# A hybrid decoder layer on eight cores: queue order, side work and the turning of MLP rows

**Profile.** How to read it: one execution, slowest core, us unless ns; L and a number is a source line. 1 busy time by engine, 2 the same in 40 slices (tenths; PEclk the granted TensorE clock), 3 DMA queues, 4 the chain that set the end, 5 groups by cost and what they waited for, 6 DMA issues and landing times.

```text
span 1111.0 us, 17862 instructions; the slowest of 8 cores (1104.1 to 1111.0 us)
## 1 busy us (share of the span) xinstructions
PE 1036.3 (93%) x5490; PEld 501.3 (45%) x5490; DVE 619.3 (56%) x969; ACT 534.2 (48%) x709; POOL 156.8 (14%) x193
## 2 busy tenths in 40 slices
PE   4977999999899999899889999999999999999995
PEld 2443545454444454575334444444444444444442
DVE  2665456325431335686953646565656565656587
ACT  5533456566766668567894652222222222222243
POOL 1111033002300201654431210000000000000023
PEclk9997999999999999999899999999999999999999
DMA  8986344224412213433384222222222222222024
GB/s 281 298 231 183 96 132 130 93 69 133 128 34 54 62 48 101 138 91 96 97 278 157 95 77 65 89 68 84 73 80 77 75 79 74 84 69 76 1 118 186
DMA packets 58090, 122.23 MB, mean 110 GB/s; under 512 B 7152, under 2 KB 24176, under 8 KB 57456
## 3 DMA queue, kind: packets, MB, share of 16 engines
q1 hardware_dynamic: 57712, 121.05, 34.9%
q10 hardware_dynamic: 288, 0.06, 0.0%
HBM read 103.65 MB, written 17.37 MB: 109 GB/s over the span
## 4 chain that ended last, share of the span: by engine, by line
PE 78%; DVE 6%; issue 5%; ACT 4%; DMA 3%; SPq 2%; POOL 1%; DVEq 0%; ACTq 0%; POOLq 0%
PE ps_JB L749 19%; PE ps_SA L768 18%; PE ps_JB L644 9%; PE ps_SA L583 9%; PE ps_OB L606 7%; PE ps_SA L725 4%; PE ps_JB L639 3%; ACT sb_BIG L858 2%; PE ps_JB L606 2%; DMA sb_BIG<-x_loc 1%; DVE sb_BIG L1287 1%; PE ps_TB L617 1%; PE ps_JB L681 1%; PE ps_JB L682 1%; DMA sb_BIG<-wtap 1%
## 5 line engine op out<-in xcount | busy, mean ns | idle before, releaser
L858 ACT ACTIVATE sb_BIG<-ps_SA 128x1024 bf16<-128x1024 f32 (+1 forms) x288 | 278.7, 998 | 93.3 <-PE ps_SA L583 67.5
L768 PE MATMUL ps_SA<-sb_BIG 128*128 128x512 bf16 x1024 | 227.6, 379 | 3.6 <-DVE sb_BIG L1287 1.8
L749 PE MATMUL ps_JB<-sb_BIG 128*128 128x512 bf16 x1024 | 227.0, 379 | 0.9 <-ACT sb_BIG L901 0.9
L901 ACT ACTIVATE sb_BIG<-ps_JB 128x512 f32<-128x512 f32 x128 | 76.1, 596 | 299.3 <-PE ps_JB L749 298.2
L583 PE MATMUL ps_SA<-sb_BIG 80*128 80x512 bf16 (+3 forms) x640 | 177.2, 358 | 24.1 <-ACT sb_BIG L858 12.3
L1287 DVE TENSOR_TENSOR sb_BIG<-ps_SA,sb_BIG 128x1024 f32<-128x1024 f32 x128 | 156.7, 1224 | 53.3 <-PE ps_SA L768 53.1
L768 PEld LDWEIGHTS ps_SA<-sb_BIG 128*128 128x128 bf16 x1024 | 96.7, 98 | 129.0 <-issue 23.4
L749 PEld LDWEIGHTS ps_JB<-sb_BIG 128*128 128x128 bf16 x1024 | 100.0, 98 | 121.6 <-issue 1.8
L1237 DVE TENSOR_TENSOR sb_BIG<-sb_BIG 128x512 bf16<-128x512 f32 x128 | 88.4, 692 | 116.6 <-ACT sb_BIG L901 116.5
L606 PE MATMUL ps_OB<-sb_BIG 128*128 128x512 bf16 (+3 forms) x512 | 133.4, 351 | 8.4 <-DVE sb_BIG L1191 8.1
L644 PE MATMUL ps_JB<-sb_BIG 128*128 128x512 bf16 x544 | 136.4, 385 | 0.0
(11 more groups left out here) (135 smaller groups left out, 963.2 us busy)
## 6 DMA issues: line engine op xcount, KB each, us to landing
sb_BIG<-w_m SPq DMA_DIRECT2D x32, 1024.0 KB, 5.2
sb_BIG<-x_loc SPq DMA_DIRECT2D x48, 512.0 KB, 5.6
sb_BIG<-w_in SPq DMA_DIRECT2D x10, 1024.0 KB, 14.1
y<-sb_BIG SPq DMA_DIRECT2D x15, 512.0 KB, 2.7
sb_BIG<-r_scratch SPq DMA_DIRECT2D x16, 256.0 KB, 4.2
sb_BIG<-k_scratch SPq DMA_DIRECT2D x8, 512.0 KB, 4.7
sb_BIG<-wtap SPq DMA_DIRECT2D x8, 512.0 KB, 6.0
sb_BIG<-w_out SPq DMA_DIRECT2D x8, 512.0 KB, 5.4
```

The lines of the kernel that those rows point to most:

```text
L749: ins = pe.matmul(JB[ft % 2][:], lhsT=W1B[fb % 2][:, k, ft * 128:(ft + 1) * 128], rhs=HN[:, k, 512 * tc:512 * (tc + 1)], start=(k == 0), s ...
L768: ins = pe.matmul(SA[ti % 2][:, half * 512:(half + 1) * 512], lhsT=FF[:, ii % 2, ft, 128 * ti:128 * (ti + 1)], rhs=W2B[:, fb % 2, ft, half ...
L858: a_exp.on(act.activation(out=PTb[:, wi % 3, 0:w], in_=SA[wi % 2][:, 0:w], func=AF.Exp, scale=0.125))
L901: a_rl.on(act.activation(out=rl[:, ft % 2, :], in_=JB[ft % 2][:], func=AF.Relu))
```

**Timings so far.**

- time, median of 3 (lowest to highest): 1112.67 us (1111.48 to 1113.56)
- the profiled execution: time, span of the slowest core: 1112.53 us, 1111.0 us
- busy: TensorE, VectorE, ScalarE, GpSimd: 1036.3, 619.3, 534.2, 156.8 us
- TensorE busy in 70 to 80, 80 to 90, 90 to 100 us of the span: 8.70, 1.14, 9.48 us
- granted clock in these three: 1.00, 0.62, 0.69
- TensorE busy in 600 to 1080 us: 476.57 us

**Computes.**

```python
xn = rms_norm(x, g_mix_norm)                          # x: (4, 4096, 1024) f32
q, k, v, u = split(xn @ w_in, [512, 1024, 1536])      # 8 heads x 64; u has 1024 columns
q, k = partial_rope(q), partial_rope(k)
# MoBA: causal attention in the own block of 256 and in the 3 past blocks
# with the largest q . mean(k of the block)
attn = moba_attention(q, k, v)
a, gte = split(u + b_glu, 2)
h = a * sigmoid(gte)
conv = swish(layer_norm(causal_depthwise_conv31(h) + b_dw))
h = x + concat([attn, conv]) @ w_out
hn = rms_norm(h, g_mlp_norm)
h = h + square(relu(hn @ w_mlp_in)) @ w_mlp_out       # 1024 -> 4096 -> 1024
return rms_norm(h, g_final)
```

**Patch.** The list of items at the opening's end gets another order: the one-hot load and the read of q come before the bias write, the writes of the first two gated tiles come before the bias read, and the loads of x tiles 12 to 16 and of the rotation tables come later. Two K projections of the next rows are taken out of chunk 0's side work and put in a slot of their own right before the first unit. VectorE copies a finished head ahead of heavy items of its slot instead of behind all items. In chunk 3 tap loads are earlier, tanh and what follows it two or three slots later; steps of the softmax denominators are later. The 16 normalized tiles of the MLP are turned by a transposing DMA that ScalarE issues, straight to `HN`, instead of by TensorE and a ScalarE copy. Three of the last normalizations of the output are moved behind the last sum.

```diff
+        d_hT = [sem("d_hT%d" % i) for i in range(4)]
...
-            G = [[("jp", job_no[job]), ("job", job_no[job])] for job in jobs] + [[]]
+            G = [[] if job in ((2, "K", 0), (2, "K", 1)) else [("jp", job_no[job]), ("job", job_no[job])] for job in jobs] + [[]]
...
-            ("kw", 2), ("ka", 0), ("ka", 1), ("cs", 2), job_half(1, 1, "Q", 0), job_half(0, 1, "Q", 1), job_half(1, 1, "Q", 1), ("bw", 0),
+            ("kw", 2), ("ka", 0), ("ka", 1), job_half(1, 1, "Q", 0), job_half(0, 1, "Q", 1), job_half(1, 1, "Q", 1),
             job_half(0, 1, "Q", 2), ("km", 0), ("cw", 3, 1), job_half(1, 1, "Q", 2), ("oh",), ("qr", 0), job_half(0, 1, "Q", 3),
-            job_half(1, 1, "Q", 3), ("cw", 4, 0), ("br", 0), ("tr", 9), ("gate", 0), ("mx", 0, 0), ("ldx", 14), ("ldx", 12),
-            job_half(0, 1, "g", 0), ("mx", 0, 1), ("cw", 4, 1), job_half(1, 1, "g", 0), ("hw", 0), ("mx", 0, 2), job_half(0, 1, "a", 0),
-            ("sq", 10), ("mx", 0, 3), ("ldx", 13), ("cs", 3), ("sel", 0), job_half(1, 1, "a", 0), ("hw", 1), ("von", 0),
-            job_half(0, 1, "g", 1), ("hw", 2), job_half(1, 1, "g", 1), job_half(0, 1, "a", 1), ("bt", 0), job_half(1, 1, "a", 1),
+            job_half(1, 1, "Q", 3), ("cw", 4, 0), ("tr", 9), ("gate", 0), ("mx", 0, 0), ("bw", 0), ("hw", 0), ("hw", 1), ("br", 0),
+            job_half(0, 1, "g", 0), ("mx", 0, 1), ("cw", 4, 1), job_half(1, 1, "g", 0), ("cs", 2), ("mx", 0, 2), job_half(0, 1, "a", 0),
+            ("sq", 10), ("mx", 0, 3), ("ldx", 12), ("sel", 0), job_half(1, 1, "a", 0), ("hw", 2), ("von", 0),
+            job_half(0, 1, "g", 1), ("ldx", 13), job_half(1, 1, "g", 1), job_half(0, 1, "a", 1), ("bt", 0), job_half(1, 1, "a", 1),
             job_half(0, 1, "g", 2), job_half(1, 1, "g", 2), ("sq", 11), ("sc", 10), ("sc", 11), job_half(0, 1, "a", 2),
-            job_half(1, 1, "a", 2), job_half(0, 1, "g", 3), job_half(1, 1, "g", 3), job_half(0, 1, "a", 3), ("ldx", 15), ("tr", 10),
-            ("ldx", 16), job_half(1, 1, "a", 3), ("hw", 3), ("tr", 11),
+            job_half(1, 1, "a", 2), job_half(0, 1, "g", 3), job_half(1, 1, "g", 3), ("tr", 10), job_half(0, 1, "a", 3), ("tr", 11),
+            job_half(1, 1, "a", 3), ("hw", 3), ("ldx", 14), ("cs", 3), ("ldx", 15), ("ldx", 16),
         ]))
-        slots.append((None, []))
+
+        slots.append((None, [job_half(n, 2, "K", i) for i in range(2) for n in range(2)]))
...
-            lag = [(0, 2, 3, 5, 8), (0, 3, 4, 7, 10), (0, 3, 4, 7, 11), (0, 5, 6, 10, 14)][m // 2]
+            lag = [(0, 2, 3, 5, 8), (0, 3, 4, 9, 12), (0, 3, 4, 9, 18), (0, 5, 6, 11, 16)][m // 2]
...
-        at(9, ("wt", 2))
-        at(12, ("wt", 3))
+        at(6, ("wt", 2))
+        at(9, ("wt", 3))
...
-                at(s_[2] + 1, ("bd", u // 2 + 2))
+                at(16 if u == 1 else s_[2] + 1, ("bd", u // 2 + 2))
...
-            at((79, 86, 95, 102)[ct], ("th", ct, 0))
-            at((80, 87, 96, 103)[ct], ("th", ct, 1))
-            at((82, 90, 99, 106)[ct], ("co", ct))
-            at((83, 91, 100, 107)[ct], ("h1", 2 * ct + 2), ("h1", 2 * ct + 3))
-        at(100, ("w1", 0))
-        at(107, ("w1", 1))
+            at((82, 88, 97, 104)[ct], ("th", ct, 0))
+            at((83, 89, 98, 105)[ct], ("th", ct, 1))
+            at((85, 92, 101, 108)[ct], ("co", ct))
+            at((86, 93, 102, 109)[ct], ("h1", 2 * ct + 2), ("h1", 2 * ct + 3))
+        at(102, ("w1", 0))
+        at(109, ("w1", 1))
...
-            def hn_transposes(i):
-                pe.wait_ge(v_hn.h, i + 1)
-                if i > 0:
-                    pe.wait_ge(a_hT.h, i)
-                for k in range(8):
-                    ins = pe.transpose(out=bf8("T")[:, k, :], in_=hn[:, i % 3, k * 128:(k + 1) * 128], identity=ident[:])
-                t_hT.on(ins)
...
                 if fb == 0:
-                    pe.wait_ge(a_hT.h, 4 * tc + 4)
+                    for q in range(4):
+                        pe.wait_ge(d_hT[q].h, 16 * (tc + 1))
...
-                hn_transposes(i)
...
-            def evac_hT(i):
-                act.wait_ge(t_hT.h, i + 1)
+            def turn_hn(i):
+                act.wait_ge(v_hn.h, i + 1)
                 act.wait_ge(t_op.h, i + 1)
-                a_hT.on(act.activation(out=HN[:, :, 128 * i:128 * (i + 1)], in_=bf8("T"), func=AF.Copy))
+                if i >= 4:
+                    act.wait_ge(d_hT[i % 4].h, 16 * (i // 4))
+                d_hT[i % 4].on(act.dma_start_transpose(out=HN[:, :, 128 * i:128 * (i + 1)], in_=hn[:, i % 3, :]), 16)
...
+                head = wi is not None and UNITS[wi][2] == UNITS[wi][3] - 1
                 for item in items:
+                    if head and (item[0] in ("km", "mx", "sel", "s1", "s2", "ls", "ln", "co", "bd") or item[0] == "job" and JOBS[item[1]][1] == "a"):
+                        copy_head(NH * UNITS[wi][0] + UNITS[wi][1], wi)
+                        head = False
                     piece(item)
-                if wi is not None:
-                    c, h, g, nu, _ = UNITS[wi]
-                    n = NH * c + h
-                    if g == nu - 1:
-                        copy_head(n, wi)
+                if head:
+                    copy_head(NH * UNITS[wi][0] + UNITS[wi][1], wi)
...
                 if i >= 3:
-                    dve.wait_ge(t_hT.h, i - 2)
+                    dve.wait_ge(d_hT[(i - 3) % 4].h, 16 * ((i - 3) // 4 + 1))
...
-                    if fb == 7 and i >= 2 and ii != 30:
+                    if fb == 7 and i >= 2 and ii != 30 and i < 14:
                         finish(i - 2)
...
-            finish(14)
+            for i in range(12, 15):
+                finish(i)
             finish(15, slice(0, 512))
             finish(15, slice(512, 1024))
```

More of the change, by code:

```diff
@@ L286, in build_program @@
         a_cast, v_cast = sem("a_cast"), sem("v_cast")
-        t_op, v_h1, a_ssq, p_rs3, v_hn, t_hT, a_hT = (sem("t_op"), sem("v_h1"), sem("a_ssq"), sem("p_rs3"), sem("v_hn"),
-                                                      sem("t_hT"), sem("a_hT"))
+        t_op, v_h1, a_ssq, p_rs3, v_hn = sem("t_op"), sem("v_h1"), sem("a_ssq"), sem("p_rs3"), sem("v_hn")
         p_vv3 = sem("p_vv3")
@@ L509, in build_program @@
                 if kind == "jp":
-                    b = ("J0", "J1", "S0", "S1", "S2", "S3")[n_job % 6] if si < A_SLOTS else ("J0", "J1")[n_job % 2]
+                    b = ("J0", "J1", "S0", "S1", "S2", "S3")[n_job % 6] if si < A_SLOTS - 1 else ("J0", "J1")[n_job % 2]
                     n_job += 1
@@ L910, in _ @@
                     up_act(0)
-                evac_hT(i)
+                turn_hn(i)
                 if i in (3, 6, 9, 12):
```

**After the run.** Run time went down by 1.1%.

The changed kernel takes 1101.53 us (median of 6) against 1112.58 us for the kernel before, both from the same comparisons. In some executions of these kernels one die is slow at a lower granted clock; one of these six (1165.55 us) is such a one, without it the median is 1100.49 us (1096.89 to 1104.99), and all times from here on leave such executions out. The ratio is 0.9887 with a 95% interval of 0.9856 to 0.9917, so the kernel is about 1.1% faster, clear of the noise. The profiled execution took 1102.57 us.

A forecast was written before the change was run, and what follows sets the result against it. It took TensorE's waits (opening, head copies, exponentials) and its transposes as the recoverable time: 11, 4, 2 and 6 us, tail at most 1, sum 23, so about 1090 us, range 1079 to 1104, chance of faster 0.9.

The forecast's parts named there:

- the opening: Opening's end, before the first scores: earlier gated-tile write, K jobs in the hole and a kept clock give 11 us.
- copying finished heads earlier: Copies of heads cost TensorE 8.1 us in nine waits; put ahead of side work, about half, 4 us, returns.
- the later tanh: Tanh no longer blocks exponentials while waiting for VectorE: about 2 us of the 12.3 us scores wait for ScalarE.
- turning the MLP's tiles by DMA: Output projection: 128 transposes taking TensorE 9.1 us leave its path; 6 us counted, since no row prices the DMA.
- the tail: End of the kernel: gains a microsecond at most.
- a start 6 to 7 us earlier: Opening's end: gated-tile write lands about 6 us earlier; start at about 82 us instead of 89.
- 3.5 us of K jobs: Opening's hole: two K jobs, 16 matmuls, fill what is left, taken from a later stretch where TensorE limits.
- 2 us of clock: After the opening's hole: 12 matmuls took 4.47 us instead of 2.59; a shorter hole keeps the clock, about 2 us.
- The step that the bias read would limit the start: Opening's end: the bias read, still behind the bias write, limits the start to about 82 us instead of 89.
- the way to the other side: Turning DMA at 6 us per tile stalls VectorE's three buffers; 16 tiles lose about 30 us: 1120 us; slower 0.06.
- its rival: MLP tile turning: 6 us per DMA against about 4 between tiles, time 1120 us; chance of slower 0.06.

**Why the prediction was right in direction and too high in gain.**

The change made the kernel 1.1% faster, 1100.5 us against 1112.6, where 1090 was forecast, within the range of 1079 to 1104 but near its upper end. The forecast was a sum of 23 us: 11 from the opening, 4 from copying finished heads earlier, 2 from the later tanh, 6 from turning the MLP's tiles by DMA; up to 1 us from the tail stood beside it. One step failed and makes nearly all of the missing 10.5 us: the head copies cost 6.5 us instead of giving 4. The turning gave 4 to 5 us instead of 6, and the opening 9 instead of 11.

With all heads copied behind the side work again the kernel took 1093.8 us, with the loads of x and weights moved away from the turning DMAs 1097.4, and with both 1089.4 and 1090.4. That the last is the 1090 of the forecast is partly luck: that kernel does without the 4 us that were counted for the copies, and its turning, with the loads away, gives more than the 6 us of the sum.

**The opening: forecast 11 us, measured about 9; right.** (The terms written there, a start 6 to 7 us earlier, 3.5 us of K jobs, that is the key projections moved into the hole, and 2 us of clock, add up to 11.5 to 12.5.) The prediction said that a queue made TensorE's hole of 10.2 us: the write of the first gated tile stood behind the write and the read of the bias, and VectorE waited for its buffer. Issued ahead of the read it landed at 78.70 us instead of 86.08 on the profiled cores. With the read alone put back ahead, the first unit started at 89.3 us instead of 85.5; before the change it was 89.9. So the order of two queue entries makes nearly all of the earlier start. The step that the bias read would limit the start was wrong in detail: it landed at 81.46 us on one core, where TensorE was on the K jobs until 84.7. The lead grew to 9.2 us at the ninth unit, and 5.6 us of it stayed with the read put back: the K jobs, the moved loads and the clock are left to make these, and were not tried apart. TensorE's granted clock in 90 to 100 us rose from 0.69 to 1.00 on the profiled cores.

**The copies of heads: forecast 4 us faster, measured 6.5 us slower; the step that failed.** A finished head is copied by VectorE out of the bank that TensorE needs next. TensorE waited 8.1 us for these copies before, and 5.0 us when they stood ahead of the side work. But the price was read from that one wait, as if VectorE's other work could take the delay. VectorE goes through its list in order: a copy that stands ahead of a sum first waits for TensorE's value matmuls, and everything behind waits with it. In chunk 0 this delayed the evacuation of gated tiles, and TensorE waited 3.2 us for their banks; with all copies behind, that wait is absent on every core. In chunk 3 a wait of 1.24 us made VectorE's tap products, which prepare the convolution's weights, run into GpSimd's squares for the layer norm: one product of 0.69 us then took 3.97, and TensorE waited 4.8 us in all for the evacuations behind such products. With only the copies of the convolution's slots put back behind, the output projection started 6.8 us earlier and the kernel took 1094.4 us. The copies ahead did help in chunks 1 and 2, by 1.8 and 3.2 us. Chunk 0 lost 3.8 and chunk 3 7.6.

The page "SBUF — State Buffer" of the Trainium skill, section "SBUF: two separate sides", says that GpSimd and VectorE, the latter in a two-port mode or with two inputs in SBUF, share a port pair that the one that starts first holds for its whole instruction, while "the other fully blocks". Beside the squares the trace agrees: the product started 0.31 us after them and ended 0.55 us after them, and a product takes 0.69 us. In which mode a product runs no row shows. Beside GpSimd's own tap product the trace does not show it: while that ran, from 461.48 to 464.31 us, VectorE's first product started at 462.74 and took 0.68 us.

**The turning by DMA: forecast 6 us, measured 4 to 5; right mechanism, but uneven.** TensorE's transposes did leave the path. From the start of the output projection to the MLP's second product the cores took 79.3 us before and 70.8 to 81.5 us after. The cause of the spread is other loads on the same DMA engines: a turning DMA lands in 2.7 us when nothing else moves, and in up to 14.3 us beside two loads of x (512 KB each), which themselves needed 12.4 and 13.1 us. VectorE then waits for one of its three buffers, 7.80 us at once on the slowest core, and TensorE for VectorE, 4.7 us. That is the way to the other side that the prediction named, but on some tiles of some cores only. With loads of x and weights moved out of the stretch it took 70.3 us on every core, 9 us less than before; 2.3 us of that were lost behind it, where VectorE then waited for the late load of the final gain. With the tiles turned by TensorE again the kernel took 1104.7 us instead of 1100.5.

In the profiled execution the mean core gained 4.9 us in this stretch and the core that ended last lost 2.1. Over all executions the kernel's time gained 4 to 5 us, about what the mean core did here; which core ends last changes from execution to execution. The prediction's term was a guess for lack of a row, and its rival reckoned with one duration for all tiles.

The page "DMA: Bandwidth & Descriptors" of the Trainium skill, section "Issuing engines are not separate DMA queues", says that DMAs of all engines run on the same 16 DMA engines and interleave. The trace agrees: the turning DMAs come from ScalarE's queue and the loads from SyncE's, and with the loads away the median landing on core 6 fell from 6.0 to 2.9 us.

**The tanh: forecast 2 us, measured about 2.** It was to stop blocking the exponentials for which TensorE waits. In the second half of chunk 3 that wait fell from 8.3 us to 6.3 on core 0 (7.8 to 6.3 on core 3, 8.6 to 6.3 on core 6). That half took 72.1 us before (unit 61 to the output projection) and 68.6 after; the other moves in it were not tried apart from the tanh.

**The tail: forecast 1 us at most, measured nothing.** The rest of the MLP took 444.0 us before and 443.9 after.

**What to carry to other kernels.**

A wait that is moved to the front of an in-order engine is paid by all that stands behind it, so price such a move by what waits for the engine's later work, and by what other engine that work will now meet. When work goes from TensorE to DMA, look at what else the queues carry in that stretch and move loads out of it first, and then at what waits for the moved loads. Read all cores, since the slowest one is the time and one core's trace can miss the spread.

**What the runs showed of the hardware.**

- Issuing one turning DMA of 128x1024 bf16 (256 KB) held ScalarE's queue for 1.23 to 1.25 us at the least, and for up to 6.97 us when the DMA engines were loaded. It moves as 1,024 packets of 256 bytes.
- Alone it landed in 2.7 us; a plain write of 512 KB to DRAM landed in 2.6 us in the same kernel.
- VectorE's 32x1024 product of f32 to bf16 took 0.69 us with GpSimd idle and 3.97 us while GpSimd squared 128x2048 f32 values (3.73 us).
